# Matmuls on constants in TensorE's waits from the last router matmuls to the first expert

## The edit

A function `keep_busy(count)` issues `count` float32 matmuls of 512 columns, with the identity table as weights and the first 512 columns of the constants' table as the moving operand, into PSUM bank 2. Nothing reads the result. The function is called at five places: once (one matmul) ahead of `turn_x2(3)`, behind a new wait for the seventh `wo_add`; six matmuls behind `router(3)`; two behind the matmuls that count places; and, in the first round alone, three ahead of `turn_tokens(0, 0)` and one behind it. Nothing is removed and nothing is moved; the other engines' programs are as before.

```diff
@@ block.tensor @@
+            def keep_busy(count):
+
+                for _ in range(count):
+                    mm(ps[:, 2, :], ident, tab[:, 0:512], True, True)
+
             w_out(0)
...
             router(1)
             turn_x2(2)
+            pe.wait_ge(wo_add, 2 * XT - 1)
+            keep_busy(1)
             turn_x2(3)
             router(2)
             router(3)
+            keep_busy(6)
 
 
             pe.wait_ge(gate_ready, 1)
...
             last.then_inc(pos_mm, 1)
+            keep_busy(2)
 
             def experts(r):
...
                 picks(0, 8)
+                if isinstance(r, int):
+                    keep_busy(3)
                 turn_tokens(0, 0)
+                if isinstance(r, int):
+                    keep_busy(1)
                 picks(8, 4)
                 over_experts(pe, step)
```

## The computation

```python
scores = jax.nn.sigmoid((t @ router_w).astype(jnp.float32))
biased = scores + router_b.astype(jnp.float32)
grp = biased.reshape(n_tok, N_GROUPS, EXPERTS_PER_GROUP)
group_score = jnp.sum(lax.top_k(grp, TOP_K)[0], axis=-1)
g_sel = jnp.argmax(group_score, axis=-1)
...
y = gates[:, 0:1] * ((jax.nn.silu(t @ w1[0]) * (t @ w3[0])) @ w2[0])
for e in range(1, N_EXPERTS):
    y = y + gates[:, e:e + 1] * ((jax.nn.silu(t @ w1[e]) * (t @ w3[e])) @ w2[e])
```

## Baseline

| | |
|---|---|
| time, median of 3 runs | 956.63 us (955.57 to 956.84) |
| the profiled execution's own time | 955.41 us |
| its span in the profile | 953.6 us |
| TensorE busy with matmuls | 886.0 us (93% of the span) |
| VectorE busy | 389.8 us (41%) |
| ScalarE busy | 196.9 us (21%) |
| mean granted TensorE clock | 0.969 |

### Its profile

How to read it: one execution, slowest core, us unless ns; L and a number is a source line. 1 busy time by engine, 2 the same in 40 slices (tenths; PEclk the granted TensorE clock), 3 DMA queues, 4 the chain that set the end, 5 groups by cost and what they waited for, 6 DMA issues and landing times.

```text
span 953.6 us, 9781 instructions
## 1 busy us (share of the span) xinstructions
PE 886.0 (93%) x3795; PEld 459.3 (48%) x3795; DVE 389.8 (41%) x801; ACT 196.9 (21%) x430; POOL 105.2 (11%) x98
## 2 busy tenths in 40 slices
PE   5999999999999999999999999999993999999970
PEld 1345465755754445555555555444552444444430
DVE  0366254654335225665576651101337422222224
ACT  0510165200011023232232220010121111112200
POOL 0000000000147300011100111110001000000003
PEclk9999999999999999999999999999995999999995
DMA  8941120300081106153242536204043499999717
GB/s 317 333 161 43 47 89 1 111 1 1 2 308 38 73 8 229 54 184 101 90 156 89 197 110 243 89 0 155 22 145 124 155 359 366 369 366 369 281 68 265
DMA packets 80862, 145.77 MB, mean 153 GB/s; under 512 B 5344, under 2 KB 38320, under 8 KB 80816
## 3 DMA queue, kind: packets, MB, share of 16 engines
q1 hardware_dynamic: 75056, 124.18, 37.8%
q0 software_dynamic: 3456, 12.58, 3.6%
q10 hardware_dynamic: 2304, 8.39, 2.2%
HBM read 132.55 MB, written 12.58 MB: 152 GB/s over the span
## 4 chain that ended last, share of the span: by engine, by line
PE 88%; DMA 4%; DVE 2%; SPq 2%; ACT 1%; issue 1%; POOL 1%; POOLq 0%; DVEq 0%; PEldq 0%
PE ps L462 84%; PE ps L465 5%; DMA arena<-in_w_in 2%; DMA arena<-ye,slot_of 1%; DMA arena<-in_mod_w 1%; SPq L377 1%; POOL arena L1676 1%; ACT arena L934 1%; DMA arena<-xd,tok_of 0%; SPq L371 0%; DMA ye<-arena 0%; DVE arena L1523 0%; POOLq L101 0%; DVE arena L1207 0%; ACT arena L1121 0%
## 5 line engine op out<-in xcount | busy, mean ns | idle before, releaser
L462 PE MATMUL ps<-arena 128*128 128x512 f32 (+8 forms) x2910 | 768.5, 446 | 11.7 <-DVE arena L1462 5.7
L462 PEld LDWEIGHTS ps<-arena 128*128 128x128 f32 (+4 forms) x2910 | 362.1, 169 | 373.9 <-issue 354.3
L934 ACT ACTIVATE arena<-ps 128x128 f32<-128x128 f32 (+2 forms) x133 | 56.1, 445 | 190.4 <-PE ps L462 143.5
L1326 DVE SCALAR_TENSOR_TENSOR arena<-arena,ps 128x512 f32<-128x512 f32 x32 | 22.0, 687 | 131.1 <-ACT arena L1024 130.9
L465 PEld LDWEIGHTS ps<-tab,arena 128*128 128x128 f32 (+1 forms) x492 | 56.6, 144 | 36.2 <-issue 29.1
L465 PE MATMUL ps<-tab,arena 128*128 128x128 f32 (+1 forms) x492 | 65.6, 275 | 8.0 <-DMA arena<-xd,tok_of 3.3
L1647 POOL TENSOR_TENSOR arena<-arena 128x512 f32<-128x512 f32 x24 | 30.4, 1265 | 279.9 <-DVE arena L1326 279.9
L1024 ACT ACTIVATE arena<-ps 128x512 f32<-128x512 f32 x32 | 19.1, 598 | 198.7 <-PE ps L462 198.7
L1612 POOL TENSOR_TENSOR stat<-stat,mhalf 128x12 f32<-128x12 f32 (+3 forms) x17 | 22.0, 1294 | 340.6 <-DVE stat L1162 340.4
L1562 DVE TENSOR_TENSOR arena<-arena,ps 128x256 f32<-128x256 f32 x16 | 6.7, 421 | 96.9 <-ACT arena L1131 96.9
L1294 DVE SCALAR_TENSOR_TENSOR arena<-arena,cond 128x512 f32<-128x512 f32 x56 | 42.6, 760 | 2.3 <-PE ps L465 0.6
(11 more groups left out here) (150 smaller groups left out, 384.8 us busy)
## 6 DMA issues: line engine op xcount, KB each, us to landing
arena<-in_moe_w SPq DMA_DIRECT2D x32, 1024.0 KB, 9.4
arena<-in_w_in SPq DMA_DIRECT2D x13, 2048.0 KB, 10.6
arena<-in_mod_w SPq DMA_DIRECT2D x16, 1024.0 KB, 5.2
arena<-in_moe_w SPq DMA_DIRECT2D x32, 512.0 KB, 10.8
arena<-in_mod_w SPq DMA_DIRECT2D x4, 2048.0 KB, 12.3
ye<-arena ACTq DMA_DIRECT2D x16, 512.0 KB, 7.6
arena<-in_w_out SPq DMA_DIRECT2D x2, 2048.0 KB, 8.5
arena<-in_x SPq DMA_DIRECT2D x4, 512.0 KB, 12.6
```

The lines of the kernel that those rows point to most:

```text
L462: return nc.tensor.matmul(o, l, r, start=start, stop=stop, skip_group_check=True)
L934: return A_(o, i, ACT.Copy)
L1326: V.scalar_tensor_tensor(merged[:, half * 4 + j, :] if g < 8 else gtmp[:, g % 2, :], th[:, g % 2, :], 1.0, ps[:, gate_bank(g)[0] + 1, :], ...
```

## Forecast, written ahead of the run

TensorE bounds the kernel (88% of the chain), at half clock from 714.04 to 741.34 us. Terms +1.3 + 1.7 - 0.9 - 2.94 = -0.8 us, applied to the median 956.63, give 955.8 us; 8-in-10 range 952.5 to 957.9.

## Measured

New time over old: 0.9971, so close to no change.

The changed kernel takes **954.27 us**, the median of 8 runs (951.13 to 955.21), against 956.57 (955.49 to 957.28, 8 runs) for the kernel before on the same chip: a ratio of 0.9971, 95% interval 0.9959 to 0.9983. By the medians that is 2.3 us faster, by the ratio 2.8, and the forecast had 0.8. (A ratio is worked out from all executions, not from the two medians, so the two can differ by up to 0.001.) On another chip the same two kernels gave a ratio of 0.9966 (0.9953 to 0.9979).

A forecast was written before the change was run, and what follows sets the result against it.

The forecast's parts named there:

- The clock falls again at about 714, behind the first filler: At the router matmuls: narrow matmuls let the clock fall despite the filler ahead of `turn_x2(3)`; sign: between 712 and 716 us.
- The six start at half clock and VectorE is 1.3 us late: Behind `router(3)`: six fillers end at 722.65 us, so VectorE reads the place counts 1.3 us late, bounds 0.7 and 1.9.
- The two behind the place counts: 0: Ahead of the first mask matmul: two fillers take 1.74 us at full clock within VectorE's 1.77, costing 0.
- The clock falls in the masks; the three run past the gather: Ahead of `turn_tokens(0, 0)`: three fillers start at half clock, take 4.95 us; transposes start 3.0 us late, bounds 1.7 and 3.7.
- The first expert gets all of 0.90 and 2.94: In `step(0, 0)`: full clock saves 0.90 us on eight token transposes and 2.94 us on the first expert's 16 records.
- What the first expert gains reaches the end nearly whole: From 747 to 920 us TensorE waits only 2.4 us in all, so a gain in `step(0, 0)` carries to the end.
- The filler ahead of `turn_x2(3)`: 0: Ahead of the last transposes before the router: one filler takes 0.87 of a 1.00 us wait; effect 0, range 0.1.
- the carrying over: At the final time: the profiled execution's difference of -0.8 us is applied to the median, 956.63, giving 955.8 us.
- the first rival: Across all filled waits: the clock stays full all the way, gaining the whole 3.84 us, to 952.8 us; chance 0.2.
- The second rival: Between router and first expert: the clock falls once, not twice, so one overrun is paid; -2.3, 954.3 us; chance 0.15.
- The third: At the three fillers: caught at half clock, the rise comes too late for the first expert; +2.5, 959.1 us; chance 0.1.
- the last: At all fillers: matmuls of an identity with constants leave the clock down; +6.7, 963.3 us; chance 0.05.

The follow-up runs named there:

- before shifted: The kernel before with two fillers (1.74 us) added ahead of the output projection: ratio 1.0040 to the kernel before, median 958.63 us.
- late fillers: The change with only the three fillers ahead of `turn_tokens(0, 0)` and the one behind it kept: ratio 1.0009 to the kernel before.
- shifted pair: The kernel before and the changed kernel, each with two fillers added ahead of the output projection: medians 958.63 and 955.36 us.
- shifted change: The changed kernel with two more fillers ahead of the output projection: ratio 0.9997 to the unshifted kernel before, median 955.36 us.

## Looking back

### Why the prediction was right, and where it was wrong

The time lay in the range (952.5 to 957.9), and the direction was right. The size was not: 0.8 us was forecast and 2.3 measured (the interval of the ratio is 1.6 to 3.9), a gain beyond 0.2%, to which I had given 0.35 against 0.53 for no change. By its own steps:

- *The clock falls again at about 714, behind the first filler.* It fell at 711.82, with all work 1.25 us earlier (0.2 us ahead of the span named as the sign, 712 to 716). Right. But it fell 1.0 us sooner against the work than in before, and the step looked at the fillers alone. The router's records, at half clock for longer, took 0.88 us more, a term that the sum lacks.
- *The six start at half clock and VectorE is 1.3 us late.* They took 7.43 us (forecast 7.56) and VectorE waited 0.94 us. Right in kind. But the 0.88 us of the router comes on top: counted from the last transposes, VectorE's copy is 1.77 us later than in before (14.10 us against 12.33), so 1.3 was 0.5 too low.
- *The two behind the place counts: 0.* They took 1.96 us and the first mask matmul came 1.78 us behind the copy. Right.
- *The clock falls in the masks; the three run past the gather.* It fell at 728.90; they took 4.52 us against 4.95, and the gather's wait is gone. Against the work the transposes start 2.6 us later than in before (forecast 3.0). Right.
- *The first expert gets all of 0.90 and 2.94.* 1.04 us for its transposes, 7.10 for its records. Right. From the last transposes to the end of the first expert the change takes 34.65 us against 35.90, a gain of 1.25 us on top of its lead (forecast 0.8).
- *What the first expert gains reaches the end nearly whole.* Wrong in this execution: the clock fell a third time, in the wait behind the first expert, and the second took 8.48 instead of 7.11. Two fillers there undo it. In the three traces of before and of before shifted there is no such fall, in the eight traces that have fillers in the waits and leave that one open there is. Why before is spared stays open.
- *The filler ahead of `turn_x2(3)`: 0.* Its cost is 0 (the last transposes start 2.07 us after the ones before them in both kernels); its gain was left out. With the late fillers and without it the kernel is 2.9 us slower, by ratios of two sets, and the stretches differ by 2.75.
- *The step that made the size wrong* is, as far as the runs show, the carrying over: "That execution lies 1.2 below the median of the three, so I carry the difference over". It took the loss of before from one execution, in which the clock fell late in the router, as that of every execution, and allowed only for a smaller loss elsewhere. The shifted pair shows the other case: a fall ahead of the router costs before another 2.7 us (49.35 against 46.61), and there the change gains 3.77. That the unprofiled executions of before often have such a fall fits their medians and their mean clocks, but no trace of one exists; it is argued, not shown. The sum's agreement with the profiled pair (-0.8 and -0.9) is chance: that pair differs by a half-clock stretch at 260 us which the change does not touch, and in the stretch that the sum is about it differs by +0.16. The range too was right in part by luck, since its wide lower side was there for the first rival, which did not happen. Its upper end for this case alone, 957.3, does not follow from the terms given: -0.1 + 1.25 would be 957.8.

The rivals: the clock never stayed full all the way. The second rival's one fall ahead of the first expert was seen in the shifted change (with another behind it), and a gain near its 2.3 us is the median, but perhaps of executions of several kinds. The third is not what happened: in the trace of the change the rise came at 732.3 us, 1.1 us before the three fillers ended. Nor is the last: the clock rose at 718.7 us, while TensorE ran nothing but the six fillers, where before, with TensorE idle, it stayed at 0.50. The advice of the Trainium skill (TensorE: Matmul & The Clock Gate, section "Why this matters for your kernels") is to avoid long idle gaps between bursts. The traces disagree with it as the only cause: in all of them but the shifted change the clock fell ahead of or during the router's matmuls, with no idle gap over 1.1 us behind the last wide matmul; the measurement decides.

### What to carry to other kernels

Where a clock gate decides, one profile is one draw: move the work by a microsecond or two, profile again, and take the loss from the spread, not from a single trace. Look for the place where the loss can fall, not only where it fell; here a filler of 0.87 us in a free wait ahead of narrow matmuls was worth more (2.9 us beside the late fillers) than the six and two behind it (about 1.2 by the ratios, which is within their intervals). Size fillers for half clock, since that is the clock they are for: with the next waits filled, four beat six by 1.1 to 1.3 us. And fill the next wait as well, or part of the gain can go there.

### What the runs showed of the hardware that I had not expected

The cost of half clock to 32 matmul records of 16 columns is large though they stream almost nothing: 6.85 to 6.89 us against 3.72 at full clock throughout. A fall comes and goes with no change in the code near it: the one at 260 us is in one trace of the kernel before and not in the other, and in the kernels shifted by 1.74 us the fall by the router was gone in the change and ahead of the transposes in before. And bf16 matmuls of 512 columns, one every 0.6 us (0.38 us each in the trace), did not keep the clock up.
